# Projecting the indexer's queries for tokens 256 to 1047 only, in two chunks of 396

## The edit

Blocks 1 to 8 are computed for columns 256 to 1047 of `ahi` and `alo` only, in two chunks of 396. Their copy out of PSUM becomes one ACT instruction, and their store to `proj_scratch` carries 792 columns. Columns 0 to 255 of these rows of `proj_scratch` stay unwritten, and no line reads them. The table of early pieces is redone: the first chunk of block 1 now ends at column 652, in row tile 5, so it is placed at tile 8 and after.

```
+RANKED = TOPK
+RANKED_CHUNKS = [(RANKED, (T - RANKED) // 2), (RANKED + (T - RANKED) // 2, (T - RANKED) // 2)]
...
+        def chunks_of(n):
+
+            return RANKED_CHUNKS if 1 <= n <= NQI else CHUNKS
...
-                    for c in chunks:
-                        t0, tn = CHUNKS[c]
+                    for c in range(len(chunks_of(n))) if chunks is None else chunks:
+                        t0, tn = chunks_of(n)[c]
...
-                 5: [(0, 0, 11, 16), (1, 0, 0, 8)],
-                 6: [(1, 0, 8, 16), (0, 1, 0, 5)],
-                 7: [(0, 1, 5, 16)],
-                 8: [(1, 1, 0, 11)],
-                 9: [(1, 1, 11, 16)]}
+                 5: [(0, 0, 11, 16)],
+                 6: [(0, 1, 0, 6)],
+                 7: [(0, 1, 6, 16)],
+                 8: [(1, 0, 0, 11)],
+                 9: [(1, 0, 11, 16)]}
...
+            if 1 <= n <= NQI:
+                nc.scalar.activation(stage[:, p, RANKED:T].rearrange("p (c t) -> p c t", c=2),
+                                     ps[:, b:b + 2, 0:RANKED_CHUNKS[0][1]], f, scale=scale).then_inc(S["evac"], 1)
+                return
...
-            act.dma_start(dst, stage[0:width, p, :]).then_inc(S[f"stored{p}"], 16)
+            t0 = chunks_of(n)[0][0]
+            act.dma_start(dst[:, t0:T], stage[0:width, p, t0:T]).then_inc(S[f"stored{p}"], 16)
...
-                    last = step(n, a, WIDTH0 if n == 0 else 128, chunks=[2])
+                    last = step(n, a, WIDTH0 if n == 0 else 128, chunks=[2 - n])
```

More of the change, by code:

```diff
@@ L343, in project, with step @@
                 last.then_inc(S["w_used"], 1)
-        def step(n, a, width=128, chunks=range(len(CHUNKS))):
+        def chunks_of(n):
+            return RANKED_CHUNKS if 1 <= n <= NQI else CHUNKS
+        def step(n, a, width=128, chunks=None):
             s, k = divmod(a, HALF)
@@ L1519, in _ @@
                 for n, c, first, end in EARLY.get(i, ()):
-                    if c == 1 and first == 0:
+                    if (n, c, first) == (0, 0, 0):
+                        pe.wait_ge(S["a_lo"], 4 * 3)
+                    elif first == 0:
                         pe.wait_ge(S["a_lo"], 4 * 6)
-                    if c == 0 and first == 0:
-                        pe.wait_ge(S["a_lo"], 4 * 3)
                     for a in range(first, end):
```

## The computation

```
u, z_pool, q, k, v, z_attn, qi, ki, wi = split(rmsnorm(h) @ w_in)
score = einsum('bth,bths->bts', wi * IH ** -0.5, relu(einsum('bthd,bsd->bths', qi, ki) * ID ** -0.5))
score = where(key <= query position, score, -inf)
vals, idx = top_k(score, 256)
```

## The kernel as it stood

| what | value |
|---|---|
| median of 3 runs | 1971.6 us (1967.1 to 1976.11) |
| the profiled execution's own time | 1974.17 us |
| its span, first to last instruction | 1972.4 us |
| PE busy | 1872.2 us, 95% |
| DVE busy | 979.0 us, 50% |
| ACT busy | 598.8 us, 30% |
| POOL busy | 235.8 us, 12% |

### Profiler output for the unedited kernel

How to read it: one execution, slowest core, us unless ns; L and a number is a source line. 1 busy time by engine, 2 the same in 40 slices (tenths; PEclk the granted TensorE clock), 3 DMA queues, 4 the chain that set the end, 5 groups by cost and what they waited for, 6 DMA issues and landing times.

```text
span 1972.4 us, 27613 instructions
## 1 busy us (share of the span) xinstructions
PE 1872.2 (95%) x11014; PEld 1705.3 (86%) x11014; DVE 979.0 (50%) x1579; ACT 598.8 (30%) x912; POOL 235.8 (12%) x236
## 2 busy tenths in 40 slices
PE   5999989999999999999999999899988999999996
PEld 4999988987799999999999999666554499999996
DVE  6401037775786665656465756654552221221365
ACT  6311135653121121111111111366654222122343
POOL 5200000002100000314151610110012000000010
PEclk9999999999999999999999999899999989999998
DMA  6132133311322222323232322423348252212485
GB/s 230 45 90 76 54 86 86 87 48 53 92 84 75 75 64 83 98 87 113 76 120 68 124 76 95 126 63 100 86 134 284 105 186 65 64 56 63 127 241 192
DMA packets 252265, 200.96 MB, mean 102 GB/s; under 512 B 24912, under 2 KB 233416, under 8 KB 249479
## 3 DMA queue, kind: packets, MB, share of 16 engines
q1 hardware_dynamic: 236273, 146.07, 26.2%
q10 hardware_dynamic: 10590, 39.84, 5.3%
q0 software_dynamic: 5312, 13.83, 2.1%
HBM read 156.20 MB, written 43.95 MB: 101 GB/s over the span
## 4 chain that ended last, share of the span: by engine, by line
PE 85%; DVE 5%; ACT 4%; DMA 2%; issue 2%; SPq 1%; ACTq 0%; DVEq 0%
PE ps L353 50%; PE ps L1832 18%; PE ps L1574 4%; PE ps L1705 4%; PE ps L1691 2%; PE ps L1765 2%; PE ps L1794 2%; PE ps L1725 1%; ACT pts L1000 1%; PE ps L1645 1%; PE ps L1815 1%; PE ps L1754 1%; DVE wlo L331 1%; DMA orow<-mix_scratch 1%; DVE score L1251 1%
## 5 line engine op out<-in xcount | busy, mean ns | idle before, releaser
L331 DVE TENSOR_TENSOR wlo<-wraw,whi 128x1024 fp32r<-128x1024 f32 x152 | 196.6, 1295 | 685.9 <-ACT whi L322 685.6
L353 PE MATMUL ps<-ahi,whi 128*128 128x350 f32 (+1 forms) x2112 | 463.7, 325 | 5.9 <-ACT stage L506 3.2
L353 PE MATMUL ps<-alo,whi 128*128 128x350 f32 (+1 forms) x2112 | 460.1, 323 | 0.0
L353 PE MATMUL ps<-ahi,wlo 128*128 128x350 f32 (+1 forms) x2112 | 459.2, 323 | 0.0
L353 PEld LDWEIGHTS ps<-ahi,whi 128*128 128x128 f32 x2112 | 359.9, 190 | 11.5 <-ACT stage L506 4.5
L353 PEld LDWEIGHTS ps<-alo,whi 128*128 128x128 f32 x2112 | 361.2, 189 | 0.0
L353 PEld LDWEIGHTS ps<-ahi,wlo 128*128 128x128 f32 x2112 | 360.8, 189 | 0.0
L1832 PE MATMUL ps<-oparts,whi 128*128 128x384 f32 (+1 forms) x1536 | 325.7, 326 | 5.6 <-DVE oparts L1389 5.6
L322 ACT ACTIVATE whi<-wraw 128x1024 fp32r<-128x1024 f32 x152 | 160.9, 1059 | 493.6 <-PE ps L353 334.1
L1832 PEld LDWEIGHTS ps<-oparts,whi 128*128 128x128 f32 x1536 | 262.8, 189 | 8.0 <-DVE oparts L1389 7.6
L1832 PE MATMUL ps<-oparts,wlo 128*128 128x384 f32 (+1 forms) x768 | 206.0, 322 | 0.0
(11 more groups left out here) (197 smaller groups left out, 1681.2 us busy)
## 6 DMA issues: line engine op xcount, KB each, us to landing
wraw<-w_in SPq DMA_DIRECT2D x88, 512.0 KB, 3.8
wraw<-w_out SPq DMA_DIRECT2D x64, 512.0 KB, 4.0
proj_scratch<-stage ACTq DMA_DIRECT2D x44, 524.0 KB, 2.7
orow<-mix_scratch SPq DMA_DIRECT2D x16, 524.0 KB, 6.8
xt<-x_prompt SPq DMA_DIRECT2D x7, 1024.0 KB, 5.6
qraw<-proj_scratch SPq DMA_DIRECT2D x24, 256.0 KB, 4.4
fh<-x_prompt SPq DMA_DIRECT2D x5, 1024.0 KB, 9.6
y_prompt<-fh ACTq DMA_DIRECT2D x5, 1024.0 KB, 4.6
```

The lines of the kernel that those rows point to most:

```text
L331: nc.vector.tensor_tensor(lo[:, s, :, 0:width], wraw[:, 2 * p + s, :, 0:width], hi[:, s, :, 0:width].bitcast(F32), ALU.subtract).then_inc( ...
L353: last = nc.tensor.matmul(ps[0:width, 3 * pair(n) + c, 0:tn], w[:, s, k, 0:width], m[:, a, t0:t0 + tn], start=(a == 0 and w is hi and m is ...
```

## On the chip

The edit saved 2.3% of the run time.

The changed kernel takes 1927.41 us (median of 4 runs, 1922.47 to 1930.85) against 1969.78 for the kernel before (4 runs): a ratio of 0.9773, with a 95% interval of 0.9751 to 0.9796. That is 42.4 us less, which is the sum that was forecast, and inside the range of 1922 to 1938. The profiled execution took 1930.31 us (span 1928.6) where before it was 1974.17 (span 1972.4), 43.9 less. A second set of 5 runs gave 1928.01 against 1972.57, ratio 0.9785 (0.9770 to 0.9800).

What follows compares the result with a forecast made beforehand. PE was taken to bound the kernel, its matmul time going with the columns. Savings of 39.7 (blocks 2 to 8), 2.4 (block 1) and 0.3 (way to the index scores) made 42.4 us: 1929.2 us, range 1922 to 1938.

Steps and rivals of the forecast that it cites:

- What bounds: Query blocks, 98 to 262 us: PE busy for 163.79 of 164 us, so each matmul removed shortens the run.
- The price of 396 columns: Projection matmuls: a line through 280 and 384 columns gives 179.8 ns at 396, between 178.5 and 181.8.
- The rule of the gap: Skill page's warm gap, N / 2.4 + 2.5 ns: a block 21.4 us before, 16.1 after; seven blocks save 36.9 us.
- Blocks 2 to 8: Query blocks after block 1: 17.43 us each instead of 23.10, saving 39.7 us for seven, 38.3 to 40.6.
- the prediction's signs: What would show it: copies 17.4 us apart, 672 matmuls in some 122 us, block 1 ending near 92.4.
- Block 1: Among the row tiles: following PE gives an end at 91.3, 3.5 us gained; less 1.1 for clock falls, 2.4.
- The way to the index scores: Behind block 8, queries through DRAM: the single copy gains 0.3 us; the shorter store nothing, up to 0.4.
- The sum: Whole kernel: 39.7 + 2.4 + 0.3 = 42.4 us saved, giving 1929.2 against the median of the runs.
- The clock taking block 1's gain: Rival at tiles 6 and 7: PE waits, clock falls, block 1 gives 0 to −4.9; 1931 to 1937; 15 in 100.
- The tiles keeping pace: Rival at block 1: no clock fall or real wait, gain 3.5 to 5.8 us; 1926 to 1928; 12 in 100.
- Later stages handing it back: Rival in later stages such as index scores, 290 to 700 us: PE waits more; 1962 to 1972; 3 in 100.
- Weights coming late: Rival in blocks 2 to 8: load, `whi` and `wlo` outlast the 8.6 us half block; slower, 1984; 2 in 100.

Runs made afterwards that it cites:

- the run with 140 columns: Against the changed kernel, blocks 3 to 8 compute only 140 of the 396 columns of each chunk, the rest stale: 1888.91 us in one run.
- the second profile: The changed kernel run once more, with nothing changed, for a second profile: 1930.55 us.
- the cut at 640: Against the changed kernel, chunks of 384 and 408 cut at column 640 instead of 652, early pieces redone, copy in two instructions: 1922.41 us in one run.

## Afterwards

### Why the prediction was right, step by step

**What bounds.** Right: PE without a wait through the query blocks, before and after the earlier trace rows, and each other engine with room.

**The price of 396 columns.** Right, and tighter than its bounds: 180.0 ns (17.28 us over 96) against 179.8 from the line, with ends of 178.5 and 181.8. Runs with 264 (121.4) and 268 columns (123.8) lie within 0.6 ns of the line too. The reach past the rows was short and both neighbours had the same form, which may be why it held. Reached to 140 columns it would have failed by 45 ns, at a floor that no row of before showed.

**The rule of the gap.** The Trainium skill's gap of N / 2.4 + 2.5 ns ("TensorE: Matmul & The Clock Gate", section "Back-to-back issue gap"), which that section gives for an isolated matmul, makes 167.5 ns for 396 columns, as an estimate. The trace has 180.0, so the row decides. (By that gap, with the mean of 349.3 columns, a block before takes 21.3 us and the saving of seven is 36.7; the prediction's 21.4 and 36.9 are a little high.) The same page of the Trainium skill, section "LDWEIGHTS (loading the stationary operand)", has columns / 1.2, which makes 106.7 ns for 128 columns, as an estimate; the run with 140 columns measured 111.7 at its floor, 5% more.

**Blocks 2 to 8.** Forecast 39.7, measured 40.7 by the distance of the copies (7 × 5.82) and 42.1 in the pair of profiles. The term that was mis-sized is the 0.17 us a block that I carried over from the old block as a price of its own; it is not there (17.28 against 96 × 179.8 ns = 17.26). The remaining 1.4 us is the clock at the start of block 2, which fell in the profile of before and not in that of after, and is chance. One figure of the prediction's signs contradicts its own sum: 163.29 less 39.7 is 123.6 us for the 672 matmuls with the cold start, not 122; measured are 122.77 with a fall and 121.21 without.

**Block 1.** Forecast 2.4, measured 3.6, of which 0.4 is that all early tiles came earlier in that run (tile 5's turns at 45.02 instead of 45.45); in the second profile it is 2.8, with those tiles 0.4 later than before. So 3.2 belongs to the change. The walk put the end of block 1 at 91.3 at full clock; it came at 91.22 and 92.08. The term that was mis-sized is the 1.1 us that I took off for falls of the clock. None came with tiles 6 and 7 in eight of nine profiles, and the one that came cost next to nothing, since the waits for the tiles took up its delay. That the tiles hold PE up was right, and the cut at 640 got 2 to 3 us of it back.

**The way to the index scores.** Forecast 0.3, measured 0.8. The copy gave 0.28 as worked out (1.11 to 0.83); the store, for which I had taken nothing of a possible 0.4, landed in 2.40 us instead of 2.71. The other 0.2 us lie in the reads and copies behind it.

**The sum.** 42.4 forecast; 42.4 between the medians, 43.9 between the profiled executions. The terms were low by 1.0, 1.2 and 0.5, the clock at block 2 added 1.4, and the later stages took 2.7 back. The hit to the tenth is luck on the scale of a few us.

**The rivals.** The clock taking block 1's gain: no; the one fall with tile 6 was taken up by waits. Tile 5's burst in the kernel before, which the prediction has as one that began cold, began at 1.00 and fell some 1.2 us in. The tiles keeping pace: no; block 1 gave 2.8 to 3.6 of 5.8, and PE still waited 1.6 us for tiles 6 and 7 in the first profile. Later stages handing it back: 2.7 us at most, no new wait of size. Weights coming late: true of this pipeline, but at a half block of 3.4 us and only once the floor that goes with 128 weight columns is out of the way, not at 8.6.

### What to carry to other kernels

When one engine is busy without a gap through a stretch and nothing else is near, price a cut by the line through two measured forms of the same instruction, then ask at what size a fixed cost takes over: here a matmul with 128 weight columns of its own stops getting cheaper somewhere between 264 and 140 columns (an estimate by the line from the 111.7 ns: at some 242). Before moving work, look whether it was filling a gap: the 48 matmuls taken from between the row tiles cost 2 to 3 of the 5.8 us that block 1 could have given, and a cut 12 columns to the left gave that back. A step ahead of a wait is often a matter of order on the engine that releases it: moving one instruction of 1.2 us saved a wait of 2.7.

### What the runs showed of the hardware that was not expected

- At 140 columns, a matmul of the projection with a weight load of 128 columns came every 111.7 ns at the full granted clock, where the line through longer ones has 66.6; with 64 weight columns it came every 65 ns. This is no floor of every load of 128 columns: the nine turns of block 0's result, whose weights are up to 128 columns of 80 rows, take 0.64 us, 71 ns each.
- The same wait of 2.7 us ahead of block 2 was followed by a fall of the granted clock to 0.50 (1.2 GHz) in some executions of the same kernel and not in others; in the two runs without the wait there was none. The fall cost 1.56 us in two otherwise equal stretches (122.77 and 121.21), and 2.9 us in the run with the cut at 640 alone (123.93, against 121.01 with the same chunks and no wait). It does not by itself explain why equal runs differ by up to 8 us here: the changed kernel's profile of 1923.19 us has it, and those of 1930.31 and 1930.55 us don't.
- Idle time alone did not bring the clock down. Around tiles 6 and 7 PE stood idle for a whole us at a time between short bursts of turns and matmuls, and the clock stayed at 1.00 in eight of nine profiles.
